# Gathering the rows of two experts at once, from a residual in two fp32r parts

**Profiler page.** One profiled execution on the slowest core, in us unless ns is written; L12 is line 12 of the kernel. 1 busy time (PEld: TensorE's weight loads), 2 busy tenths in 40 slices (PEclk: granted clock), 3 DMA queues, 4 the chain that ended last, 5 costly groups with the idle time before them and its releaser, 6 DMA issues.

```text
span 1059.1 us, 16191 instructions
## 1 busy us (share of the span) xinstructions
PE 956.7 (90%) x5582; PEld 597.9 (56%) x5583; DVE 445.5 (42%) x1131; ACT 272.1 (26%) x521; POOL 141.2 (13%) x116
## 2 busy tenths in 40 slices
PE   6979998989999989984999999999999999999930
PEld 6768886656788966882344434444444444444410
DVE  3963224666467433469223223333332333232336
ACT  4333114776431334031111111111111111111101
POOL 0600000300033003165000000000000000000015
PEclk9989999999999999976999999999999999999975
DMA  9553223021222221452299769999999999999843
GB/s 349 215 139 123 80 87 141 2 76 36 81 80 80 80 79 47 159 236 82 80 354 423 307 237 375 419 425 424 423 424 427 423 422 425 427 423 423 353 157 123
DMA packets 50125, 255.87 MB, mean 242 GB/s; under 512 B 7777, under 2 KB 9825, under 8 KB 29601
## 3 DMA queue, kind: packets, MB, share of 16 engines
q1 hardware_dynamic: 44256, 248.60, 58.7%
q0 software_dynamic: 2752, 4.20, 1.1%
q10 hardware_dynamic: 3072, 2.46, 0.8%
HBM read 248.89 MB, written 11.34 MB: 246 GB/s over the span
## 4 chain that ended last, share of the span: by engine, by line
PE 75%; DVE 9%; DMA 6%; POOL 3%; ACT 3%; issue 3%; SPq 0%; ACTq 0%; POOLq 0%; DVEq 0%
PE PS L1680 20%; PE PS L1690 10%; PE PS L1334 7%; PE PS L1335 7%; PE PS L1336 7%; PE PS L1636 6%; DMA units<-in_w_up 4%; PE PS L1441 2%; PE PS L1457 2%; DVE Q L1276 2%; PE PS L1720 2%; DVE w_lo L912 2%; PE PS L1682 1%; PE PS L1556 1%; PE PS L1602 1%
## 5 line engine op out<-in xcount | busy, mean ns | idle before, releaser
L1682 PE MATMUL PS<-units,Q 128*64 128x512 f32 x560 | 247.5, 596 | 0.0
L1680 PE MATMUL PS<-units,Q 128*64 128x512 f32 x544 | 240.4, 596 | 3.2 <-issue 2.7
L1680 PEld LDWEIGHTS PS<-units,Q 128*64 128x64 f32 x544 | 74.3, 138 | 148.8 <-issue 148.8
L1690 PE MATMUL PS<-units,Q 128*64 128x512 f32 x280 | 126.1, 595 | 5.1 <-DVE Q L1276 5.1
L1692 PE MATMUL PS<-units,Q 128*64 128x512 f32 x280 | 127.0, 598 | 0.0
L535 POOL DMA_INDIRECT y_dram<-Q,sidx x32 | 29.4, 920 | 487.4 <-DVE sidx L1255 473.2
L1262 DVE TENSOR_TENSOR Q<-lnB,PS 64x512 f32<-64x512 f32 x35 | 24.2, 690 | 163.0 <-ACT lnB L816 163.0
L1636 PE MATMUL PS<-XKV,Q 128*64 128x512 bf16 x288 | 87.5, 386 | 1.8 <-DVE Q L1190 1.5
L1637 PE MATMUL PS<-XKV,Q 128*64 128x512 bf16 x288 | 87.5, 386 | 0.0
L816 ACT ACTIVATE lnB<-PS 64x512 f32<-64x512 f32 x35 | 20.6, 588 | 224.6 <-PE PS L1682 224.6
L1682 PEld LDWEIGHTS PS<-units,Q 128*64 128x64 f32 x560 | 76.5, 138 | 0.0
(11 more groups left out here) (224 smaller groups left out, 1776.9 us busy)
## 6 DMA issues: line engine op xcount, KB each, us to landing
units<-in_w_up SPq DMA_DIRECT2D x32, 2048.0 KB, 16.5
units<-in_w_down SPq DMA_DIRECT2D x32, 2048.0 KB, 14.5
units<-in_w_gate SPq DMA_DIRECT2D x31, 2048.0 KB, 12.2
units<-in_w_in SPq DMA_DIRECT2D x4, 2048.0 KB, 8.9
units<-in_xkv SPq DMA_DIRECT2D x3, 2048.0 KB, 14.0
units<-in_w_out SPq DMA_DIRECT2D x2, 2048.0 KB, 7.7
units<-in_xq SPq DMA_DIRECT2D x2, 2048.0 KB, 8.3
units<-in_xo SPq DMA_DIRECT2D x2, 2048.0 KB, 8.4
```

Source lines behind the costliest of these rows:

```text
L1680: nc.tensor.matmul(PS[0:HALF, s, :], xgT(u)[:, k, slots], gate[:, k, :], start=(k == 0), stop=(k == KC - 1))
L1682: last = nc.tensor.matmul(PS[HALF:P, s, :], xgT(u)[:, k, slots], up_w(u)[:, k, :], start=(k == 0), stop=(k == KC - 1))
L1690: nc.tensor.matmul(PS[0:HALF, 5 + s, :], hidT(u)[:, k, slots], down_w(u)[:, k, 0:512], start=(k == 0), stop=(k == FC - 1))
```

**Starting point.**

| what | before |
| --- | --- |
| time, median of 3 | 1059.28 us (1059.06 to 1059.72) |
| the profiled execution's own time | 1060.84 us |
| its span | 1059.1 us, granted clock 0.96 |
| busy: PE, DVE, ACT, POOL | 956.7, 445.5, 272.1, 141.2 us |
| chain that ended last | PE 75%, DVE 9%, DMA 6%, POOL 3%, ACT 3%, issue 3% |
| DMA share and GB/s, 560 to 600 us | 1.01, 422 |
| the same, 600 to 640 us | 0.57, 219 |
| the same, 800 to 900 us | 1.01, 424 |
| the same, 900 to 1000 us | 1.01, 423 |
| us from issue to landing, gate, up, down: whole run | 12.2, 16.5, 14.5 |
| the same, issued after 960 us | 17.9, 22.4, 20.1 |
| transposes of the hidden rows (L1720) of visits 4 to 8 begin at | 587.3, 612.1, 637.3, 654.8, 669.5 us |
| multiplication by ALPHA on GpSimd (L541): begins, takes | 490.90, 10.60 us |
| L1173 on VectorE, a tensor_tensor of 128x128 f32 like L1174 | 0.29 us |
| first gate matmul of the first expert (L1680) begins at | 504.06 us |

**Reference program.**

```python
def hierarchical_moe(h, ...):          # h: (512, 1024)
    g_logits = xt @ w_group + b_group          # 4 groups, the first one taken
    e_logits = xt @ w_router + b_router        # 8 experts a group, the first two taken
    gate = one_hot(group) * g_p * softmax(top two)
    for g in range(4):
        for e in range(8):                     # 32 experts, 1024 -> 512 -> 1024
            hid = silu(xt @ w_gate[g, e]) * (xt @ w_up[g, e])
            y = y + (gate[:, g, e:e + 1] * hid) @ w_down[g, e]
    return y
h = layer_norm(ALPHA * h + hierarchical_moe(h, ...), ln3_g, ln3_b)
```

**Patch.** The residual is kept as two fp32r parts, `h2_hi` and `h2_lo`, in rooms of their own; H itself is freed and takes the gate weights of the third expert. The rows of two experts, up to 64 slots of each, are gathered by one set of full-width matmuls: one column half in the first visit of the pair before, the other in the second, where all transposes follow. A pair in which either expert has over 64 tokens gathers the second slots too. H is made again from its parts by VectorE after the second pair. ALPHA goes into the gate weights (1/ALPHA) and the last norm's epsilon.

```diff
-        h2_part = lambda i: (XKV[:, 2048 * i:2048 * i + 2048] if i < 2 else Q[:, 7168:9216]).bitcast(BF16).rearrange(
-            "p (t f) -> p t f", t=NT)
-        rest = Q[:, 6144:7168]
-
-        xg = lambda s: lnG[:, 0:512] if s else Q[:, 6656:7168]
+        h2_hi = parts("h2_hi", 6 * UNIT + 4096 + 9216 + 4096, 4096)[:, :].rearrange("p (t f) -> p t f", t=NT)
+        h2_lo = parts("h2_lo", 6 * UNIT + 4096 + 5120, 4096)[:, :].rearrange("p (t f) -> p t f", t=NT)
+        h2_half = lambda part, b: (h2_lo if part else h2_hi)[:, :, 512 * b:512 * b + 512]
+
+        xg = lambda s: R2[:, 2048 + 1024 * s:3072 + 1024 * s].rearrange("p (b f) -> p b f", b=2)
         silu = lnB[:, :].rearrange("p (b f) -> p b f", b=2)
-        yrow = lambda u: Q[:, 4608 + 1024 * u:5632 + 1024 * u]
+        yrow = lambda u: R2[:, 1024 * u:1024 + 1024 * u]
         xgT = lambda u: Q[:, 1024 * u:1024 + 1024 * u].rearrange("p (k s) -> p k s", k=KC)
+        pair_xgT = Q[:, 0:2048].rearrange("p (u k s) -> p k u s", u=2, k=KC)
         hid = Q[:, 2048:2560]
         hidT = lambda u: Q[:, 2560 + 512 * u:3072 + 512 * u].rearrange("p (k s) -> p k s", k=FC)
-        in_bf16 = lambda start: Q[:, start:start + 256].bitcast(BF16).rearrange("p (t s) -> p t s", t=NT)
-        pick = lambda u: in_bf16(3584 + 256 * u)
-        ranked = lambda u: in_bf16(4096 + 256 * u)
+        picked = parts("picked", 6 * UNIT + 4096 + 3584, 1024)[:, :].rearrange("p (z t s) -> p z t s", z=2, t=NT)
+        ranked = lambda u: Q[:, 4608 + 256 * u:4864 + 256 * u].bitcast(BF16).rearrange("p (t s) -> p t s", t=NT)
         gate_w = lambda u: unit(3 * u).rearrange("p (k n) -> p k n", k=KC)
-        gate_w2 = R2[:, :].rearrange("p (k n) -> p k n", k=KC)
+        gate_w2 = H[:, :, :].rearrange("p t f -> p (t f)").rearrange("p (k n) -> p k n", k=KC)
...
             sp.wait_ge(logits_done, NT)
+            sp.wait_ge(hi2_ok, NT)
+            sp.wait_ge(lo2_ok, NT)
             sp.dma_start(runs(gate_w2), gate_src[2]).then_inc(gate_w2_in, 16)
...
+                eps = EPS if n < 3 * NT else EPS / ALPHA ** 2
+                link(nc.gpsimd.tensor_scalar(rstd[:, t:t + 1], meanvar[:, t, 1:2], eps, None, ALU.add))
...
-            def h2_parts(t):
-
-                pool.wait_ge(parts_act, 2 * t + 1)
-                nc.gpsimd.tensor_tensor(rest, H[:, t, :], h2_part(0)[:, t, :], ALU.subtract).then_inc(rest_ok, 1)
-                pool.wait_ge(rest_ok, t + 1)
-                pool.wait_ge(parts_act, 2 * t + 2)
-                nc.gpsimd.tensor_tensor(h2_part(2)[:, t, :], rest, h2_part(1)[:, t, :], ALU.subtract).then_inc(part_ok, 1)
-                pool.wait_ge(part_ok, t + 1)
+            def split_h2(t):
+
+                pool.wait_ge(hi2_ok, t + 1)
+                nc.gpsimd.tensor_tensor(h2_lo[:, t, :], H[:, t, :], h2_hi[:, t, :].bitcast(F32), ALU.subtract).then_inc(lo2_ok, 1)
...
-            nc.gpsimd.tensor_scalar(H[:, :, :].rearrange("p t f -> p (t f)"), H[:, :, :].rearrange("p t f -> p (t f)"),
-                                    ALPHA, None, ALU.mult).then_inc(alpha_ok, 1)
...
-            def h2_parts(t):
+            def split_h2(t):
 
                 act.wait_ge(h_ok, 2 * NT + t + 1)
-                nc.scalar.activation(h2_part(0)[:, t, :], H[:, t, :], ACT.Copy).then_inc(parts_act, 1)
-                act.wait_ge(rest_ok, t + 1)
-                nc.scalar.activation(h2_part(1)[:, t, :], rest, ACT.Copy).then_inc(parts_act, 1)
-
-            h2_parts(0)
+                nc.scalar.activation(h2_hi[:, t, :], H[:, t, :], ACT.Copy).then_inc(hi2_ok, 1)
...
-            def rows_of(s, count):
+            def rows_of(s, b, count):
 
                 act.wait_ge(rows_done[s], count)
-                nc.scalar.activation(xg(s), PS[:, 2 + s, :], ACT.Copy).then_inc(rows_ok[s], 1)
-
-            def xgt_of(u, s, count):
+                nc.scalar.activation(xg(s)[:, b, :], PS[:, 2 + s, :], ACT.Copy).then_inc(rows_ok[s], 1)
+
+            def xgt_of(s, b, count):
+
                 act.wait_ge(xt2_done[s], count)
-                dst = xgT(u).rearrange("p (b c) s -> p c b s", b=2)[:, :, :, HALF * s:HALF * s + HALF]
-                nc.scalar.activation(dst, from_halves(s), ACT.Copy).then_inc(xgt_ok[s], 1)
-
-            first_n = act.value_load(countJ[:, 0:1], min_val=0, max_val=SEQ)
-            rows_of(0, 1)
-            xgt_of(0, 0, 1)
-            with act.If(first_n > HALF):
-                rows_of(1, 1)
-                xgt_of(0, 1, 1)
+                nc.scalar.activation(pair_xgT[:, 4 * b:4 * b + 4, :, HALF * s:HALF * s + HALF],
+                                     PS[:, 2 + b, :].rearrange("p (c u s) -> p c u s", c=4, u=2), ACT.Copy).then_inc(xgt_ok[s], 1)
+
+            first_peak = act.value_load(peakJ[:, 0:1], min_val=0, max_val=SEQ)
+            for b in range(2):
+                rows_of(0, b, b + 1)
+                with act.If(first_peak > HALF):
+                    rows_of(1, b, b + 1)
+                with act.Else():
+                    act.sem_inc(rows_ok[1], 1)
+            for b in range(2):
+                xgt_of(0, b, b + 1)
+            with act.If(first_peak > HALF):
+                for b in range(2):
+                    xgt_of(1, b, b + 1)
             with act.Else():
-                act.sem_inc(rows_ok[1], 1)
-                act.sem_inc(xgt_ok[1], 1)
+                act.sem_inc(xgt_ok[1], 2)
...
-                    rows_of(0, p * 2 + (u + 2))
-                    with act.If(then > HALF):
-                        rows_of(1, p * 2 + (u + 2))
+                    rows_of(0, u, p * 2 + (u + 3))
+                    with act.If(peak > HALF):
+                        rows_of(1, u, p * 2 + (u + 3))
                     with act.Else():
                         act.sem_inc(rows_ok[1], 1)
-                    xgt_of(1 - u, 0, p * 2 + (u + 2))
-                    with act.If(then > HALF):
-                        xgt_of(1 - u, 1, p * 2 + (u + 2))
-                    with act.Else():
-                        act.sem_inc(xgt_ok[1], 1)
+                    if u:
+                        for b in range(2):
+                            xgt_of(0, b, p * 2 + (b + 3))
+                        with act.If(peak > HALF):
+                            for b in range(2):
+                                xgt_of(1, b, p * 2 + (b + 3))
+                        with act.Else():
+                            act.sem_inc(xgt_ok[1], 2)
...
-            def pick_rows(u, col):
-
-                for t in range(NT):
-                    last = ts(pick(u)[:, t, :], iota_s[:, :], posJ[:, t, col], None, ALU.is_equal)
-                last.then_inc(pick_ok, 1)
+            def pick_rows(cols):
+
+                for s in range(2):
+                    slots = iota_f[:, HALF * s:HALF * s + HALF].unsqueeze(1).unsqueeze(1).to_broadcast([P, NT, 2, HALF])
+                    tt(picked[:, s, :, :].rearrange("p t (u s) -> p t u s", u=2), slots,
+                       posJ[:, :, cols].unsqueeze(3).to_broadcast([P, NT, 2, HALF]), ALU.is_equal).then_inc(pick_ok, 1)
 
             def rank_rows(u, col):
 
@@ -1196,11 +1202,13 @@
                     last = ts(ranked(u)[:, t, :], iota_s[:, :], posJ[:, t, col], rankJ[:, t, col], ALU.is_equal, ALU.mult)
                 last.then_inc(ranked_ok, 1)
 
-            pick_rows(0, slice(0, 1))
+            pick_rows(slice(0, 2))
...
+            link(last)
+            tt(peakJ, countJ[:, 0::2], countJ[:, 1::2], ALU.max).then_inc(table_ok, 1)
...
-            link(tt(gatew[:, :, 0], small[:, 8, :], small[:, 6, :], ALU.mult))
+            link(stt(gatew[:, :, 0], small[:, 8, :], 1.0 / ALPHA, small[:, 6, :], ALU.mult, ALU.mult))
...
+                    if u == 0:
+                        for s in range(2):
+                            dve.wait_ge(rows_done[s], p * 2 + 2)
+                        pick_rows(slice(2 * p + 2, 2 * p + 4) if isinstance(p, int) else bass.ds(p * 2 + 2, 2))
                     dve.wait_ge(idxmm_done, p * 2 + (u + 1))
-                    pick_rows(u, col_of(p, u + 2))
                     rank_rows(u, col_of(p, u + 2))
...
+            visits(1)
+
+            for s in range(2):
+                dve.wait_ge(gu_done[s], 3)
+            for t in range(NT):
+                last = tt(H[:, t, :], h2_hi[:, t, :].bitcast(F32), h2_lo[:, t, :].bitcast(F32), ALU.add)
+            last.then_inc(h_back, 1)
+            with dve.Fori(2, pairs) as p:
...
-            def gather(u, s):
-
-
-                slots = slice(HALF * s, HALF * s + HALF)
+            def gather(s, b):
+
+
                 for t in range(NT):
-                    for i in range(3):
-                        first, end = (t == 0 and i == 0), (t == NT - 1 and i == 2)
-                        nc.tensor.matmul(PS[0:HALF, 2 + s, :], pick(u)[:, t, slots], h2_part(i)[:, t, 0:512], start=first, stop=end)
-                        last = nc.tensor.matmul(PS[HALF:P, 2 + s, :], pick(u)[:, t, slots], h2_part(i)[:, t, 512:1024],
```

(155 more changed lines are left out.)

**After the run.** About level: a run takes 0.27% less time than it did.

| what | before | after |
| --- | --- | --- |
| time, median of 20 | 1060.01 us (1058.18 to 1061.56) | 1056.99 us (1055.24 to 1059.52) |
| ratio, 95% interval | | 0.9973 [0.9966, 0.9980] |
| profiled execution: its time, its span | 1060.84, 1059.1 us | 1057.01, 1055.3 us |

The changed kernel is faster by 3.0 us, 0.27%. Forecast were 1053 us, 6.3 us less than before.

What follows compares the result with a forecast made beforehand. TensorE and the weight DMA were taken as nearly level limits, with the DMA stream setting the end after visit 7. From 1059.3 us, 3 us in visits and 3.5 us ahead of the loop gave 1053 us, range 1046 to 1057.5.

Steps and rivals of the forecast that it cites:

- the weight stream sets the end: Expert loop: behind visits 5 and 6 the DMA never pauses, so its restart at visit 7's gate and up matmuls counts.
- fewer GpSimd operations give back about 3.5 us on the router's path: Ahead of the loop: GpSimd's operations stretch VectorE's; one GpSimd operation a tile instead of two gives back about 3.5 us.
- the longer first gather takes the room of the ranking's stall: Before the first expert: the ranking's stall goes, but the first pair's longer gather with its transposes fills that room: nothing gained.
- visits 0 to 6 save 3 us up to the restart of the stream: Visits ahead of visit 7: about 6 us saved by the gather, less 2.5 us for second slots, leaves 3 us.
- The gather's saving: Each visit: 24 bf16 matmuls in 2.8 us become eight fp32r in 1.8 us, about 0.9 us less of TensorE.
- The second slots: Visits 0 to 6: two pairs gather second slots in both visits and wait for a copy, costing 2.5 us.
- The way to a slower kernel that was named: Second visits' bunched copies, transposes and picks make TensorE wait over 1.2 us a visit: 15.1 us period, 1066 us; slower 0.05.

**Why the prediction was right in its frame and wrong in its size.**

**The cause of the outcome.** The kernel got 3.0 us faster because GpSimd no longer holds up VectorE ahead of the expert loop, and not because the gather is cheaper. With GpSimd's work put back into the changed kernel (each subtraction twice, and four multiplications where the one by ALPHA stood) it took 1060.4 us, as much as the kernel before. In that trace 2.2 us of the loss lie between the router's logits and the first picks, and 1.7 us are a lower clock at the loop's start, of which more below. With ALPHA's multiplication alone taken out of the old kernel it took 1054.2 us, 5.6 less, where the whole change brought 3.0. The rest of the change therefore costs about 3 us net, although it takes 15 us of work from TensorE. In the traces of these two kernels the new gather costs 3.9 us ahead of the loop and 1.6 us in the visits, and the halved subtractions give 2.9 us back.

**That the weight stream sets the end: right.** A visit is TensorE's work for one expert. The transfers of weights pause while visits 5 and 6, with over 64 tokens each, hold the buffers, and restart for good at the gate and up matmuls of visit 7. From about 660 us to the last experts the DMA moved some 424 GB/s in both kernels, and from the restart to the end it was 406.4 us before and 405.5 after. A cut of 22 us of TensorE work from visit 8 on brought 1.3 us; a cut of 10 us up to visit 7 brought 9.4. The Trainium skill, "DMA: Bandwidth & Descriptors", section "Where 436 GB/s comes from", gives 435.2 GB/s as the ceiling of the 16 ports into SBUF, and about 358 GB/s for transfers from HBM, which the 424 measured here exceed. By the 435.2, as an estimate, no order of the work lifts the 424 by more than 3%. The traces agree with that ceiling: neither profile has a slice of the span above 427 GB/s.

**That fewer GpSimd operations give back about 3.5 us on the router's path: nearly right, 2.9 us.** From the logits to the first picks it was 10.50 us, and is 7.61. With each subtraction made twice it was 9.84. The Trainium skill, "SBUF — State Buffer", section "Who interferes with whom", says that a VectorE instruction with two SBUF inputs contends with a GpSimd instruction that reads SBUF, that one in a two-port mode contends with GpSimd too, and that whoever issues first has the shared port pair for the whole instruction while the other fully blocks. The trace before agrees: a VectorE operation with two inputs of 128x128, 0.29 us when alone, began 0.07 us into a subtraction of 2.12 us and ended 0.14 us behind it, and the ranking began 0.03 us behind the start of the 10.60 us multiplication and ended 0.34 us behind its end.

**That the longer first gather takes the room of the ranking's stall: right.** From the first picks to the first gate matmul it was 16.15 us, and is 16.58. The old gather without the multiplication needs 12.65, so the new one costs 3.9 us here: four sets of eight matmuls and sixteen transposes before the first expert can begin, where the first expert's own rows used to do. A part of the 3.9 is the clock: the new gather's matmuls ran 5.5 us at 1.2 GHz before they changed to 2.4, those of the old gather in that trace 2.7. The clock was not in the sum: in the traces the first gate matmuls ran 3 us at 1.2 GHz before and at 2.4 GHz after, which is 1.6 us. That part of the gain wasn't foreseen.

**The step that failed: that visits 0 to 6 save 3 us up to the restart of the stream.** They cost 1.6 us: 133.00 us before, 134.61 after, between the issues of up weights behind the gate and up matmuls of visit 0 and of visit 7. Two terms were mis-sized.

- The gather's saving, put at 0.9 us a visit and 6 us in all, is 0.46 us, or 3.3 us in seven visits: a plain visit went from 14.72 to 14.25 us. The gather itself saves 0.64 us: its 24 matmuls took 2.72 us and its eight take 1.98, and they begin 0.1 us later. The rest went with the transposes of gathered rows. In the first visit of a pair none stand behind those of the hidden rows any more, but TensorE gains nothing by it: it waits 0.83 us for VectorE's copy of the hidden rows, twelve times behind visit 7 and 10.0 us in all, where it waited 0.17. In the second visit, where eight stand, it takes 0.3 us more than before.
- The second slots, put at 2.5 us for two pairs, cost about 4.9 us (an estimate: the 1.6 us lost and the 3.3 us that seven plain visits save). A pair with one expert of over 64 tokens gathers them in both visits. The two visits ahead of the first such pair grew by 1.2 and 3.0 us. In the second of them sixteen matmuls in 3.8 us stand where 24 shorter ones took 2.7, and sixteen transposes with a wait in 2.6 us where four took 0.9 us up to the down matmuls. The two visits behind them, where the old kernel had its own second gathers, gave back 1.5 and took 0.4.

**The way to a slower kernel that was named: it didn't come.** TensorE was to wait over 1.2 us in each visit, and 0.83 us in every second one is what the trace has. The visits of 15.2 us behind 790 us come from the weights: TensorE waits there for up matrices.

**The sum.** Forecast were -3.5 ahead of the loop, 0 for the stall and the longer gather, -3 in the visits: -6.5 us. The trace has -2.9, +0.4, -1.6 for the clock, +1.6, and -1.3 outside these stretches: -3.8 us for the two profiled executions, -3.0 by the medians. The kernel still got faster because the relief of VectorE, and in this trace the clock, outweighed a gather that cost time. The cheaper gather, nearly half of the forecast gain, brought none of it.

**What stays open.** Taking the multiplication out alone was put at 2 us and brought 5.6. In its trace 2.4 us of that are the ranking's stall, and 2.7 us are the clock: 1.1 in the first gather and 1.6 over the first gate matmuls. The changed kernel starts its loop at 2.4 GHz in two of three traces and at 1.2 GHz in the third, with the same code up to there. The mean granted clock of whole executions points the same way: 0.963 to 0.965 in the six without the multiplication, 0.960 to 0.966 in twenty of the changed kernel, 0.958 to 0.963 in twelve with GpSimd's work put back and 0.959 to 0.963 in the kernel before. So a higher clock often came with the relief of VectorE, but why, and how many of the 3.0 and 5.6 us it makes in an average execution, wasn't settled. A kernel with the old gather and both reliefs of VectorE wasn't run.

**What to carry to other kernels.**

Where a transfer stream sets the end, work taken from the computing engine counts only ahead of the last moment at which the stream stands still for want of room: find that moment in the trace and sum the savings up to it, visit by visit. When several changes come together, price each alone: here a side effect, one GpSimd operation less, brought 5.6 us on its own, more than the whole change with its 3.0, and the main idea, the gather for two experts, cost time. Batching two items makes the first one wait for both, and lets a rare large item make its neighbour pay too.

**What the runs showed of the hardware.**

One multiplication of 128x4096 on GpSimd, 10.60 us, held VectorE's four rankings for 10.91 us; four multiplications of 128x1024, 11.39 us together, let eight rankings through in 3.90 us (1.87 us with GpSimd idle). So where such an operation can't be avoided, pieces held VectorE up less here. The first gate matmuls of the same code took 0.59 us each at 2.4 GHz in one execution and 1.06 us at 1.2 GHz in another; in the 4 us ahead of them TensorE was busy 2.37 us in the first and 2.23 in the second.
